# Layer 1 of a hybrid decoder trunk: delta gates moved beside the values' convolution, other step lengths

## The edit

The tile of gate rows (8 columns, `T_AB`) is made after the keys' tiles, as the ninth of a half, in place of the thirteenth. The need of the delta gates is lowered to match, so in half a their steps run in the slots of the values' tiles. The seven steps of half a's gates have 28 slots in place of 14; two steps of each chunk of half a's delta rule have one slot more. The delta rule's transposes of the values wait for the values' SiLU.

```diff
@@ projection
             for slot, t0 in ((T_Q, 0), (T_K, 4), (T_V, 8)):
+                if slot == T_V:
+                    tile(half, 0, "proj", 0, cols_view(even, E_A, 2 * HEADS), slot=T_AB, norm=norm)
                 for t in range(4):
                     tile(half, 0, "conv", t0 + t, cols_view(even, (t0 + t) * P), slot=slot + t, norm=norm,
                          silu=(slot, slot + 4) if t == 3 else ())
-            tile(half, 0, "proj", 0, cols_view(even, E_A, 2 * HEADS), slot=T_AB, norm=norm)
@@ DeltaGates.__init__
-        self.paces = [2] * 7 if half is FIRST else [8, 6, 6, 4, 8, 4, 6, 4, 4]
+        self.paces = [3, 3, 5, 5, 3, 6, 3] if half is FIRST else [8, 6, 6, 4, 8, 4, 6, 4, 4]
@@ DeltaGates.vector
-        dve.wait_ge(c.evac_done, c.first["proj", 0, half.name] + 13)
+        dve.wait_ge(c.evac_done, c.first["proj", 0, half.name] + 9)
@@ Delta.__init__
-            block = [3, 4, 2] + [2, 2] * (LEVELS - 1) + [1, 1, 2]
+            block = [4, 4, 2] + [2, 2] * (LEVELS - 1) + [2, 1, 2]
@@ Delta.tensor
             last.then_inc(*did("kn"))
+            pe.wait_ge(c.silued, c.silued_at[c.first["proj", 0, half.name] + 12])
             for h in range(HEADS):
                 last = t.transpose(E[:, h], x[:, h], c.ident[:])
@@ make_phases, even
-        c.delta_gates[n] = DeltaGates(c, half, area(f"gates_{n}", kept, more), at + 13)
+        c.delta_gates[n] = DeltaGates(c, half, area(f"gates_{n}", kept, more), at + 9)
```

## The computation

```python
proj = h @ w_in
qkv, z, a, b, q_sw, k_sw, v_sw = _split(proj, [...])
conv, new_buf = causal_conv(qkv, conv_buf, conv_w)      # width 4
conv = jax.nn.silu(conv)
qd, kd, vd = _split(conv, [512, 512, 512])
qd = l2norm(qd by head) * 128 ** -0.5
kd = l2norm(kd by head)
beta = sigmoid(b)
g = -exp(a_log) * softplus(a + dt_bias)
o_dn, S = gated_delta_chunked(qd, kd, vd, g, beta, S0)   # G = cumsum(g) in a chunk, T = inverse of a triangle
...
o_sw, new_k, new_v = swa_attention(q_sw, k_sw, v_sw, ...)
out = concat([gated o_dn, o_sw]) @ w_out
```

## The kernel as it stood

| | |
|---|---|
| median of 3 runs | 2615.24 us (2614.76 to 2617.84) |
| the profiled execution: time, span | 2616.5 us, 2614.8 us |
| granted TensorE clock, mean | 0.996 |
| PE busy | 2560.6 us (98%) |
| DVE busy | 1402.1 us (54%) |
| ACT busy | 1002.3 us (38%) |
| POOL busy | 300.6 us (11%) |

### One profiled run, no edit

One profiled execution on the slowest core, in us unless ns is written; L12 is line 12 of the kernel. 1 busy time (PEld: TensorE's weight loads), 2 busy tenths in 40 slices (PEclk: granted clock), 3 DMA queues, 4 the chain that ended last, 5 costly groups with the idle time before them and its releaser, 6 DMA issues.

```text
span 2614.8 us, 49413 instructions
## 1 busy us (share of the span) xinstructions
PE 2560.6 (98%) x21576; PEld 2247.9 (86%) x21576; DVE 1402.1 (54%) x2126; ACT 1002.3 (38%) x1504; POOL 300.6 (11%) x303
## 2 busy tenths in 40 slices
PE   8999899999999999999999999999999999999998
PEld 6668898777778778899999999987877889999998
DVE  5656776644466664465554355366455445433434
ACT  4334356433354442354233233344343334422332
POOL 0210003100000020142200020132101002000001
PEclk9999999999999999999999999999999999999999
DMA  5213122222342343322233334322254433333332
GB/s 173 74 50 115 43 57 74 73 67 66 96 122 73 114 134 97 90 66 74 75 89 96 89 83 155 90 74 81 73 162 129 129 96 115 95 91 89 95 92 82
DMA packets 428863, 244.31 MB, mean 93 GB/s; under 512 B 11814, under 2 KB 420893, under 8 KB 428128
## 3 DMA queue, kind: packets, MB, share of 16 engines
q1 hardware_dynamic: 428648, 241.15, 32.0%
HBM read 220.85 MB, written 21.10 MB: 93 GB/s over the span
## 4 chain that ended last, share of the span: by engine, by line
PE 90%; DVE 5%; ACT 3%; issue 1%; DMA 1%; SPq 0%; POOL 0%; DVEq 0%; ACTq 0%; POOLq 0%
PE ps L610 78%; PE ps L1294 1%; DVE w_lo L532 1%; ACT w_hi L526 1%; PE ps L2622 1%; PE ps L2638 1%; PE ps L2637 1%; PE ps L2641 1%; PE ps L1833 1%; PE ps L1822 1%; PE ps L1386 1%; PE ps L1364 0%; PE ps L1850 0%; DMA ds_states<-state_dn 0%; PE ps L1388 0%
## 5 line engine op out<-in xcount | busy, mean ns | idle before, releaser
L526 ACT ACTIVATE w_hi<-w_raw 128x1024 fp32r<-128x1024 f32 x384 | 406.7, 1059 | 1139.5 <-PE ps L610 1134.8
L610 PE MATMUL ps<-act_hi,w_hi 128*128 128x260 f32 (+1 forms) x2688 | 741.8, 330 | 2.5 <-DVE act_lo L786 1.1
L610 PE MATMUL ps<-act_hi,w_lo 128*128 128x260 f32 (+1 forms) x2688 | 716.7, 321 | 0.0
L610 PE MATMUL ps<-act_lo,w_hi 128*128 128x260 f32 (+1 forms) x2688 | 714.8, 320 | 0.0
L532 DVE TENSOR_TENSOR w_lo<-w_raw,w_hi 128x1024 fp32r<-128x1024 f32 x384 | 477.0, 1242 | 155.1 <-ACT w_hi L526 154.8
L610 PEld LDWEIGHTS ps<-act_hi,w_hi 128*128 128x128 f32 x2688 | 445.8, 189 | 58.8 <-issue 15.4
L610 PEld LDWEIGHTS ps<-act_hi,w_lo 128*128 128x128 f32 x2688 | 446.0, 189 | 40.5
L610 PEld LDWEIGHTS ps<-act_lo,w_hi 128*128 128x128 f32 x2688 | 446.0, 189 | 35.6 <-issue 1.0
L842 DVE TENSOR_TENSOR x<-x,ps 128x512 f32<-128x512 f32 (+1 forms) x160 | 110.4, 690 | 298.6 <-PE ps L610 298.2
L610 PE MATMUL ps<-op_hi_a,w_hi 128*128 128x512 f32 x640 | 261.1, 408 | 0.9 <-DVE op_lo_a L819 0.9
L610 PE MATMUL ps<-op_hi_b,w_hi 128*128 128x260 f32 x1280 | 260.5, 285 | 1.1 <-DVE w_lo L532 1.1
(11 more groups left out here) (582 smaller groups left out, 2484.0 us busy)
## 6 DMA issues: line engine op xcount, KB each, us to landing
w_raw<-mlp_w_up SPq DMA_DIRECT2D x128, 512.0 KB, 4.1
w_raw<-mlp_w_down SPq DMA_DIRECT2D x128, 512.0 KB, 3.8
w_raw<-gla_w_in SPq DMA_DIRECT2D x48, 512.0 KB, 3.8
w_raw<-even_w_in SPq DMA_DIRECT2D x44, 512.0 KB, 3.8
w_raw<-even_w_out SPq DMA_DIRECT2D x16, 512.0 KB, 4.0
w_raw<-gla_w_out SPq DMA_DIRECT2D x16, 512.0 KB, 3.8
x_store_b<-x SPq DMA_DIRECT2D x2, 2080.0 KB, 10.1
x<-x_store_b SPq DMA_DIRECT2D x2, 2080.0 KB, 8.7
```

The costliest lines, as they stand in the source:

```text
L526: c.nc.scalar.activation(c.w_hi[:, slot], c.w_raw[:, slot], ACT.Copy).then_inc(c.hi_done, 1)
L610: last = t.matmul(c.ps[:, bank + i, 0:half.width], w[:, slot, k, :], x[:, k, half.cols(i)], start=(k == 0 and n == 0), stop=(k == KT - 1 a ...
```

## Timing with the edit

The edit cost 0.97% of the run time.

The changed kernel takes 2640.35 us in the median of 4 runs (2636.98 to 2643.58), the kernel before, timed beside it, 2615.0 us: a ratio of 1.0097, with a 95% interval of 1.0085 to 1.0110. The change makes the kernel 25.4 us slower. The profiled execution has a span of 2638.7 us against 2614.8, and a mean granted clock of 0.991 against 0.996.

The account below looks back on a forecast made before the run. TensorE's dense products were taken to bind where the change acts. The gates' stage was to net 2 us (9 saved, much returned) and the delta rule 4, so 6 us less: 2609.2 us, between 2601.0 and 2616.5.

Parts of the forecast that it names:

- still ends earlier than before: Delta rule of half a: its longer steps' slots are dense work done anyway, and it ends earlier than in the old kernel.
- the waits for the unit factor go: Gates of half a: two TensorE waits for the factor made by ScalarE, 5.1 us of 5.6 us idle time, could go.
- a backlog on VectorE: Gates among four convolutions: 5.0 us scaling and 1.9 us scan against 3.6 us free; 3.3 us or more reach TensorE.
- the SiLU costs another 4 us: First chunk of the delta rule: it newly waits for the values' SiLU behind the VectorE backlog, an estimated 4 us.
- 9 us saved: Stage of the delta gates: idle time of 5.6 us and clock loss of about 3.4 us could together go.
- 3.4 of them of clock: Two stretches of the delta gates: granted clock of 0.94 and 0.83 loses about 3.4 us, which could go.
- 7 lost: Gates and first chunk: of 9 us saved much returns, 3.3 us or more by late weight halves, 4 by the SiLU.
- the case that it gave for a slower kernel: All 6.9 us on VectorE become waits, SiLU adds 4, clock falls 3.4, delta rule wins nothing: 2620.5 us; slower 0.11.
- The longer steps: Delta rule: a slot (0.67 us) ahead of waits on chunk rest and left values saves at most 2.7 and 2.0, counted 4.

## Looking back

### Why the prediction was wrong

The prediction was 2609.2 us, faster by 6; the kernel took 2640.35 us, slower by 25.4. The step that failed was one clause: that the delta rule "still ends earlier than before". It was taken to cost nothing. The steps of the mixer are interleaved with the dense tiles slot by slot, so starting them earlier puts every later step beside other dense work. This shift is the main cause. Leaving 10 slots empty ahead of the delta rule, and changing nothing else, gave 2611.47 us, 4.3 less than the kernel before.

**The loss in three parts.** Three runs add the same 10 empty slots to the changed kernel, each in another place. Against the kernel before, timed beside each, the change is +25.4 us; with the empty slots behind the delta rule +11.1; behind its first chunk +4.5; ahead of the first chunk -4.3. The differences are what the shift costs in each part. The split is rough: the losses of the stages (a stage's loss is the idle time of TensorE in it plus what the lower clock took), added up over each trace, fall by 10.5, 8.4 and 7.7 us at the same three steps.

- 14.3 us in window attention of half a and all that follows. With window attention 10 slots earlier, TensorE waited 1.8 us in the finish of half a, 2.8 us for the unit factor of half b's gates, 2.1 us for the load of the samples' states and 1.8 us for the samples' scores. With window attention back on its old slots none of these waits is above 0.9 us, and the clock takes 2.0 us in place of 5.0 in the stages of window attention and half b's gates. For the factor of half b's gates the trace shows what was met: on ScalarE a table load and the SiLU of half b (L743, 1.94 us, to 448.3 us) stand right ahead of the two steps that make it.

  The wait for window attention's own scores is mostly another matter. It was 2.2 us before, 4.7 after the change, and still 3.9 with the 10 slots behind the delta rule and 4.2 with them ahead of it, where window attention stands on its old slots both times. After the change, and with the slots ahead of the delta rule:

```profile
PE ps L1824 <- DVE window_a_scores L1963: 4.7, 3, 3.6
...
PE ps L1824 <- DVE window_a_scores L1963: 4.2, 2, 2.5
```

  It went back to 2.1 us only when half b's tile of gate rows was put back too (below). Between 345 and 360 us VectorE was busy for 14.79 of 15 us after the change, 11.68 before, with low weight halves, scores and convolutions of half b's values in turn:

```profile
349.30 1.22 DVE L533 TENSOR_TENSOR w_lo<-w_raw,w_hi 128x1024 fp32r<-128x1024 f32 x1
...
350.91 1.40 DVE L1963 SCALAR_TENSOR_TENSOR window_a_scores<-window_a_distance,ps 128x256 f32<-128x256 f32 x4
352.23 0.74 DVE L904 SCALAR_TENSOR_TENSOR proj_b<-conv_in,vcols,proj_b 128x512 f32<-128x512 f32 x1
...
354.87 2.28 DVE L1971 TENSOR_REDUCE window_a_max<-window_a_scores 128x8 f32<-128x2048 f32 x1
```

- 6.6 us in chunk 1, which meets the norm of half b. For half b's first tile, ScalarE makes the norm's logarithm and exponential. Before, both were done by 197.2 us. In the changed kernel the copies of the fifth level of chunk 1's inverse stand right ahead of them:

```profile
206.54 1.27 ACT L1437 ACTIVATE delta_a_inv_t<-delta_a_inv_blocks 32x128 f32<-32x128 f32 x4
207.82 1.28 ACT L645 ACT_TABLE_LOAD   x1
209.12 0.69 ACT L645 ACTIVATE rb_early<-ps,eps 128x520 f32<-128x520 f32 x1
```

  TensorE stood idle for 2.1 us until the logarithm was done, and the clock was low after it, which took 5.1 us. Chunk 1 also waited 3.4 us for its inverse's blocks, where it waited 0.8 with the 10 empty slots ahead of it. Its loss was 13.7 us without them and 4.0 with them.
- 8.8 us in chunk 0 and beside it, the largest piece being the wait for the values' SiLU. With the 10 slots ahead of chunk 0 in place of behind it, chunk 0 lost 4.9 us and not 10.6, the gates 0.8 and chunk 1 1.2 less. In the changed kernel a ScalarE step of chunk 0 comes first in program order, then the SiLU's table load and the SiLU itself, which ends at 126.4 us, and the transposes of the values wait 3.9 us for it:

```profile
123.23 1.28 ACT L743 ACT_TABLE_LOAD   x1
124.53 1.91 ACT L743 ACTIVATE proj_a<-proj_a 128x2048 f32<-128x2048 f32 x1
```

  The rest of what chunk 0 lost more than before is longer waits for the inverse's blocks (2.4 us against 0.8) and the chunk rest (1.7 against 0.6) and 1.6 us of low clock.

**What the prediction had right.** It named three mechanisms in the stage of the gates: the waits for the unit factor go (5.1 us, gone), a backlog on VectorE of 3.3 us or more reaches TensorE (waits of 2.7 us for a weight half and 1.2 us for the scaling), and the SiLU costs another 4 us (3.9 us). It set 9 us saved, 3.4 of them of clock, against 7 lost. Gates and chunk 0 together lost 12.7 us before and 15.3 after, so this part came out at +2.6 and not -2: the low clock did not go away (1.6 us each in the two stages), and the inverse's blocks came late. In the case that it gave for a slower kernel, at 2620.5 us, the clock falls as before and the SiLU adds 4, as they did, but all 6.9 us of the gates' work on VectorE become waits, which they did not. Even that case is a small part of the 25.4. And the gates' move by itself won little: with the delta rule back on its old slots and steps, the gates' stage lost 8.3 us against 9.0 before, for waits of 4.9 us for low weight halves came in place of the 5.1 us.

**The longer steps.** They were to win 4 us from waits on the chunk rest and the left values. In the changed kernel the waits on the left values went, but those on the chunk rest grew from 4.7 to 5.7 us, so a slot more ahead of a wait did not help where VectorE was late for another reason. With the old step lengths in the changed kernel the time was 2630.6 us, 10 less; that is not the price of the longer steps, but comes of chunk 1 then missing the norm (3.7 us lost in place of 13.7, and no wait for the logarithm). With 10 empty slots ahead of the delta rule and the longer steps kept, chunks 1 to 3 lost 15.9 us (2.8 + 7.0 + 6.1) where they lost 22.4 before (5.7 + 7.4 + 9.3), so most of what that kernel won lies there; whether the steps or the new place won it was not tried apart.

**The order in half b.** The tile of gate rows was moved in both halves, but half b's gates start only when half a's mixer is done, so nothing there can gain from it. What it does is to make the values' tiles one later, so that one more convolution falls into window attention of half a (134 VectorE operations in that stage against 125, 3.0 us more). With 10 empty slots and the old order in half b the kernel took 2606.68 us, 8.3 less than the kernel before; with the new order 4.3 less. The stage of window attention lost 2.9 us in the first and 7.9 in the second, with 2.1 and 4.2 us of waiting for its scores. The prediction did not look at half b at all.

**What stays open.** Of the 14.3 us, the part behind half b's delta rule was not tried alone. The trace shows there a wait of 2.1 us for the load of the samples' states (0.4 before) and one of 1.8 us for the samples' scores; neither is above 0.3 us once window attention stands on its old slots, but what delays them was not found. Why the clock fell at one collision and not at another stays open too.

### What to carry to other kernels

In a kernel whose engines interleave two streams of work by a fixed schedule, a change of where one stream starts, or of one step's length, moves everything behind it; price it by listing which heavy steps of the one stream meet which heavy tiles of the other before and after. When such a change disappoints, give the slots back as empty ones at different places: where the time comes back is where the collision was. Here 10 empty slots were worth about 30 us (25.4 + 4.3). Move a tile only where something waits for it; in the half where nothing did, the move cost about 4 us.

### What the hardware showed

The low clock lasted longer than the idle time that came before it. In the changed kernel and in the one with window attention on its old slots alike, 2.1 us of idle time at 208 us were followed by a stretch in which TensorE was busy all the time and the clock had a mean of 0.66 of 2.4 GHz, which took 5.1 us (0.34 x 15). After:

```profile
195.00:210.00 15.00, 12.93 (x273) 9.31 (x271) 4.60 (x11) 5.54 (x12) 0.00 (x0) 1.00 0.16 44
210.00:225.00 15.00, 15.00 (x65) 11.66 (x66) 7.99 (x12) 9.03 (x13) 0.00 (x0) 0.66 0.49 177
```

With the delta rule 10 slots later, a gap of 1.9 us at 204 us was followed by no low clock: the two stretches of 15 us that begin at 195 and 210 us both have 1.00. A small collision thus cost more in clock than in waiting, and the length of a gap alone does not tell.

Two VectorE operations of chunk 0, on 128x128 with both operands in SBUF, took 1.37 and 1.25 us after the change, where GpSimd was at work on products of its own at the same time; the same two lines have a mean of 0.29 us in chunks 2 and 3 of the kernel before, in whose chunk 0 the second took 1.26 us, beside a GpSimd product too. The Trainium skill's page "SBUF — State Buffer" (section "Summary: rules for kernel authors") says that when a VectorE operation has two SBUF inputs while GpSimd's reads SBUF, the one that issues second is blocked until the first is done. The trace agrees: the first of the two ended at 135.1 us, just after the GpSimd product that had run from 132.7 to 135.0 us.
